# When GpSimd may start the low parts of a stage's first weight slots: dropping the wait for the first half of the norm

**Profile.** One profiled execution on the slowest core, in us unless ns is written; L12 is line 12 of the kernel. 1 busy time (PEld: TensorE's weight loads), 2 busy tenths in 40 slices (PEclk: granted clock), 3 DMA queues, 4 the chain that ended last, 5 costly groups with the idle time before them and its releaser, 6 DMA issues.

```text
span 3424.4 us, 47806 instructions
## 1 busy us (share of the span) xinstructions
PE 3339.6 (98%) x18294; PEld 2907.2 (85%) x18294; DVE 2390.9 (70%) x3146; ACT 1550.0 (45%) x1911; POOL 231.0 (7%) x272
## 2 busy tenths in 40 slices
PE   8999999999999999999999999999998999999998
PEld 7888888878888878887999998899996888888887
DVE  6877777785555576666899967777557666556566
ACT  4444444444444444443687754444443434443442
POOL 0000000010000013621100000000001100000000
PEclk9999999999999999999999999999999999999999
DMA  6455555545554543543333356645544555555553
GB/s 255 164 183 184 185 185 184 205 166 192 173 181 175 179 185 136 177 167 142 138 119 118 117 202 225 201 154 178 173 156 161 189 191 186 189 190 185 185 190 128
DMA packets 91491, 598.44 MB, mean 175 GB/s; under 512 B 10816, under 2 KB 11024, under 8 KB 30656
## 3 DMA queue, kind: packets, MB, share of 16 engines
q1 hardware_dynamic: 83952, 557.95, 45.4%
q0 software_dynamic: 7376, 38.26, 3.2%
HBM read 590.84 MB, written 5.32 MB: 174 GB/s over the span
## 4 chain that ended last, share of the span: by engine, by line
PE 66%; issue 16%; DVE 13%; DVEq 4%; ACT 2%; ACTq 0%; POOL 0%; DMA 0%; POOLq 0%; SPq 0%
PE banks L731 18%; PE banks L733 18%; PE banks L732 18%; DVE WL L698 3%; DVE xc L1442 1%; PE banks L749 1%; PE banks L751 1%; PE banks L750 1%; PE banks L1087 1%; DVEq L2685 1%; PE banks L1612 1%; DVE stats L847 1%; DVEq L2675 1%; DVE xc L1439 1%; PE banks L3340 1%
## 5 line engine op out<-in xcount | busy, mean ns | idle before, releaser
L698 DVE TENSOR_TENSOR WL<-raw,WH 128x2048 fp32r<-128x2048 f32 (+2 forms) x565 | 1192.2, 2116 | 468.1 <-ACT WH L690 454.3
L690 ACT ACTIVATE WH<-raw 128x2048 fp32r<-128x2048 f32 (+2 forms) x575 | 1017.2, 1774 | 771.0 <-PE banks L733 681.8
L731 PE MATMUL banks<-WH,XH 128*128 128x512 f32 (+2 forms) x2784 | 1056.7, 380 | 22.7 <-POOL WL L714 9.0
L733 PE MATMUL banks<-WH,XL 128*128 128x512 f32 (+2 forms) x2784 | 1032.2, 371 | 0.0
L732 PE MATMUL banks<-WL,XH 128*128 128x512 f32 (+2 forms) x2784 | 1030.8, 370 | 0.0
L731 PEld LDWEIGHTS banks<-WH,XH 128*128 128x128 f32 x2784 | 525.6, 189 | 108.1 <-issue 18.3
L733 PEld LDWEIGHTS banks<-WH,XL 128*128 128x128 f32 x2784 | 525.1, 189 | 80.9
L732 PEld LDWEIGHTS banks<-WL,XH 128*128 128x128 f32 x2784 | 526.2, 189 | 77.7 <-issue 1.9
L731 PE MATMUL banks<-WH,YH 128*128 128x512 f32 x976 | 387.6, 397 | 2.3 <-DVE YL L2787 2.0
L733 PE MATMUL banks<-WH,YL 128*128 128x512 f32 x976 | 380.4, 390 | 0.0
L732 PE MATMUL banks<-WL,YH 128*128 128x512 f32 x976 | 380.2, 390 | 0.0
(11 more groups left out here) (454 smaller groups left out, 3574.3 us busy)
## 6 DMA issues: line engine op xcount, KB each, us to landing
raw<-in_stream SPq DMA_DIRECT2D x447, 1024.0 KB, 4.8
raw<-in_stream SPq DMA_DIRECT2D x68, 768.0 KB, 4.1
raw<-in_stream SPq DMA_DIRECT2D x60, 512.0 KB, 3.5
gain<-in_gains POOLq DMA_DIRECT2D x9, 1024.0 KB, 5.0
arow<-acs_scratch POOLq DMA_DIRECT2D x8, 1024.0 KB, 5.0
offs<-in_ln_b POOLq DMA_DIRECT2D x4, 1024.0 KB, 8.0
acc<-in_x SPq DMA_DIRECT2D x4, 512.0 KB, 8.3
turns_scratch<-trig POOLq DMA_DIRECT2D x16, 128.0 KB, 2.4
```

Of the source, the lines that this page charges most:

```text
L690: nc.scalar.activation(WH[:, n.first % PARTS, at], raw[:, n.first % RING, at], ACT.Copy).then_inc(hi_ready, 1)
L698: nc.vector.tensor_tensor(WL[:, n.first % RING, at], raw[:, n.first % RING, at], WH[:, n.first % PARTS, at].bitcast(F32), ALU.subtract).th ...
L731: nc.tensor.matmul(out, xh[:, k0 + k, at], wh[:, k, lo:hi], start=start, stop=False)
L733: ins = nc.tensor.matmul(out, xl[:, k0 + k, at], wh[:, k, lo:hi], start=False, stop=stop)
```

**Starting point.**

| what | us |
|---|---|
| median of 3 runs | 3424.21 |
| the profiled execution, its own time | 3426.03 |
| span of its instructions | 3424.4 |
| TensorE busy with matmuls | 3339.6 (98%) |
| VectorE busy | 2390.9 (70%) |
| ScalarE busy | 1550.0 (45%) |
| GpSimd busy | 231.0 (7%) |

**Task.**

```
h = x
for kind in (ssd, fox, mla, s5):            # first block
    h = layer_norm(ALPHA * h + mixer_kind(h), g, b)
x = h + mixed(rms_norm(h)) @ w_out          # second block: attention (MIX)
x = x + cross_attention(rms_norm(x), rms_norm(mem))          # CROSS
x = x + conv_glu_ffn(rms_norm(x))                            # FFN
y = rms_norm(x)
```

**Modification.**

`first_lows` loses its wait. It still stands after the power of row tile 0, and each low part still waits for its high part (`hi_ready`) and for the low part before it (`lo_ready`). The parameter `r`, which served only the wait, goes from `first_lows`, `norm_powers` and their five calls. No instruction of any other engine changes.

```diff
-    def first_lows(pool, slot, r):
+    def first_lows(pool, slot):
 
-        pool.wait_ge(src_ready, 4 * (r - 1) + 2)
         for n in range(slot, slot + (1 if slot == S5_SLOT else 2)):
             low_in_halves(pool, n)
...
-    def norm_powers(pool, slot=None, r=None):
+    def norm_powers(pool, slot=None):
 
         for tt in range(TT):
             served_pool[0] += 1
             power(pool, served_pool[0], tt, tt + 1)
             if tt == 0 and slot is not None:
-                first_lows(pool, slot, r)
+                first_lows(pool, slot)
...
-        norm_powers(pool, FOX_SLOT, 1)
+        norm_powers(pool, FOX_SLOT)
...
-        norm_powers(pool, MLA_SLOT, 2)
+        norm_powers(pool, MLA_SLOT)
...
-        norm_powers(pool, S5_SLOT, 3)
+        norm_powers(pool, S5_SLOT)
...
-        norm_powers(pool, CROSS_SLOT, 7)
+        norm_powers(pool, CROSS_SLOT)
         load_norm(pool, 8)
-        norm_powers(pool, FFN_SLOT, 8)
+        norm_powers(pool, FFN_SLOT)
```

**Estimate beforehand.** TensorE, busy 98% of the span, was taken as the bound, so only its waits at seams count. Costs 2.65 + 2.65 + 4.65 + 3.8 + 0 = 13.75 us gave 3438 on the median (3439.8 profiled); 8-in-10 range 3426 to 3443.5.

**Effect.** New time over old: 1.0033, so close to no change.

The changed kernel takes 3436.59 us, the median of 7 runs (3430.86 to 3442.17), against 3424.21 us before in as many (3421.28 to 3426.82): a ratio of 1.0033, 95% interval 1.0023 to 1.0043. The span of the profiled execution grew from 3424.4 to 3435.7 us, by 11.3.

The account below looks back on a forecast made before the run.

Parts of the forecast that it names:

- Who blocks whom: VectorE norm passes and GpSimd low halves: an SBUF read lock taken per instruction, in turn; tile 0's norm 4.7 us later.
- Served once: Rival: VectorE keeps the read for both norm passes; 3.1 us lost in all, 3427 us; chance 0.12.
- does nothing: Rival: GpSimd is still held by high parts or by VectorE; 3424 us; chance 0.08.
- FOX and MLA: Two seams: tile 0's norm 4.7 us later, 2.0 us of blocking at tile 1's norm gone; cost 2.65 us each.
- The give-back of 2.0 us: FOX and MLA: the second norm begins when GpSimd is idle, so its 2.0 us of blocking disappear.
- half 1 gets the read before L996: FOX: first low half reads at about 720.5, ahead of L996 at 720.57 or later; L996's first pass waits 2.3 us.
- S5: Seam with one slot of two halves, over before the second norm, so nothing given back: cost 4.65 us.
- The filler: S5: 60 filler transposes of 6.77 us on TensorE hide nothing and move along with VectorE's low part.
- CROSS: RMS norm seam: 2.2 us at full clock plus some 1.6 us for lower clock; cost 3.8 us.
- FFN: Last seam: VectorE's second pass is queued first, GpSimd gets the read at 2664.0; cost 0.
- The low parts simply come earlier: Rival: norm passes and low halves run beside each other; 5.2 us won in all, 3419 us; chance 0.10.
- it falls at every seam: TensorE's longer waits also drop its clock at FOX, MLA and S5: 18.2 us lost, 3442; upper part of forecast's 0.70.

Follow-up runs that it names:

- write-only runs: Changed kernel, GpSimd's low halves replaced by memsets: 3427.85 us, ratio 1.0003; again with the real low part of slot n + 1 at S5: 3421.58 us, ratio 0.9983.
- the quarters: Changed kernel with each low part made in four quarters of 512 columns instead of two halves: 3429.64 us beside 3426.55, ratio 1.0007.
- second profile: The changed kernel run once more, unaltered, in a second comparison with the kernel before: 3435.10 us beside 3427.23, ratio 1.0024.
- alone: Kernel before, wait removed at one seam only. At S5: 3431.06 us beside 3426.55, ratio 1.0013. At CROSS: 3429.76 us beside 3427.23, ratio 1.0008.
- FFN alone: Kernel before, wait removed at the FFN seam only: 3426.43 us beside 3426.30, ratio 1.0004.

**Why the prediction was right, point by point.**

**Who blocks whom.** Shown: the lock is per instruction and goes back and forth. The two rows that carried it, the power served between two passes and the tiny instruction between two low halves, were enough. The write-only runs take it away, the quarters scale it. "Served once" and "does nothing" fell with the first pair of 6.59 us.

**Its size was too large.** I let each blocked pass wait for a whole record of 2.39 us less what was already over. It waits 2.05 us: a half takes 2.36 us from start to start, so some 0.3 us of it do not block, and the same 0.3 us stand between a quarter's 1.25 us from start to start and the 0.95 us that it blocks. So the norm of tile 0 is 4.1 us late and not 4.7, and the pair is 6.59 and not 7.2.

**FOX and MLA.** Forecast 2.65 each, measured 2.1 (MLA against seams that hold no half clock). Both hold 3.4 us of half clock in the changed kernel, and it adds nothing to the 2.1: VectorE's passes L995 of tile 1 are 2.1 us later too, counted from the aggregate, and TensorE still waits for VectorE behind them. One detail of the forecast failed: the transposes of tile 1 were to wait for L996, and they follow TensorE's own products without idle time, since these ran partly at half clock. The give-back of 2.0 us came as said, and so did the wait before the first product (3.33 us, forecast 3 to 4). At FOX the step "half 1 gets the read before L996" holds by 0.6 us in the two profiles of the changed kernel, but not in every execution: it hangs on when TensorE frees the place for the high part.

**S5.** Forecast 4.65, measured 5.1 and, in the second profile and alone, 4.9. That nothing is given back is right. The filler was said to move along and hide nothing, which is so, but the sum left out that it runs partly at half clock behind a wait of 3.3 us in place of 0.7: 8.2 to 8.4 us in place of 6.8. Of these 1.4 to 1.7 us, 0.8 to 1.0 are left at the end of the seam (4.9 and 5.1 less the 4.1 of the lock). This and the smaller lock nearly cancel, so the closeness of the forecast is in part luck.

**CROSS.** Forecast 3.8, measured 4.6, then 3.1, and 3.2 alone. The order of work was forecast at 2.2 us; VectorE's second norm is 1.9 us late. The rest, 1.3 to 2.7 us, is what the clock adds, forecast 1.6. It was the only seam with a term for the clock in the sum.

**FFN.** Forecast 0, measured 0.1 and 0.0. The second pass was first in line, as said, but by little: the high part is done at 2672.11 + 1.92 = 2674.03, the second pass began at 2673.99 (2672.79 + 2.48, less one pass of 1.28). Both profiles of the changed kernel and that of FFN alone come out this way.

**The other side.** "The low parts simply come earlier" was priced at 5.2 us won. The write-only run won 5.6 (2.7 to 8.9 by its interval), 4.0 of them at the seams. MLA came as priced (2.0), FOX won more (1.7 against 1.1), CROSS less (0.8 against 2.1) and FFN lost 0.4, so the total agrees better than its parts. It counts the same two things as the price did, low parts that come earlier and a second norm that is no longer blocked; how much is due to each stays open.

**The sum.** 13.75 forecast, 11.3 between the spans, 12.4 between the medians, 7.9 in the second comparison. So the path and the sign are right, and the sum is somewhat too large: it lies within the first interval (8 to 15 us) and above the second (5 to 11). That the first median comes so near is in part luck, as errors of both signs at the seams cancel and the medians themselves differ by 4.5 us. What stays open is the clock: the case "it falls at every seam" came true in the changed kernel's profile (3.4 us of half clock at FOX, MLA and S5 each, 10.2 at CROSS), though at FOX and MLA TensorE then waits for VectorE anyway (1.67 us at FOX, 1.42 at MLA). How much of the loss is clock these runs don't settle, since its stretches move from one execution to the next, in the kernel before too.

**What to carry to other kernels.**

A wait that seems to hold an engine back for nothing may keep it out of another's way: before taking it out, look which two-input VectorE passes would then run beside GpSimd instructions that read SBUF, and who waits for these passes. Such a pass waits for one GpSimd instruction each time, so what stands on the critical path pays the length of the pieces; shorter pieces make it cheaper, and two quarters take 0.14 us more than a half (2 x 1.25 against 2.36). To price a seam, look at one row where the two already collide (here 4.49 in place of 2.47 us), not at averages: GpSimd was 7% busy.

**What the runs showed that I had not expected.**

A drain on GpSimd behind its own transfer commands held it for 5.46 us, where most drains between its other writes cost 0.1 us and those beside VectorE's norm passes 0.2 to 1.5; that the transfers are the reason was not tried by itself. And the same seam can differ by 1.4 us between two executions through where half clock falls (MLA of the kernel before 26.10 against 24.68, CROSS of the changed one 26.13 against 24.70), while VectorE's pairs repeat to 0.02 us in the two profiles of the changed kernel: single spans could not have told the parts of this change from one another, the seams in the timelines could.
